# Closing sums of a mixture-of-experts block: a third token tile summed by TensorE in place of VectorE

**Profile.** The page is one execution under the profiler, slowest core; times in us unless marked ns, Lnnn a source line. Parts: engine busy times, 40 slices in busy tenths (PEclk is TensorE's granted clock), DMA queues, the critical chain, the costliest instruction groups (busy, mean ns, idle before and its releaser), DMA issues.

```text
span 1225.4 us, 16661 instructions
## 1 busy us (share of the span) xinstructions
PE 1165.9 (95%) x6191; PEld 921.4 (75%) x6193; DVE 909.8 (74%) x1163; ACT 738.3 (60%) x893; POOL 86.7 (7%) x138
## 2 busy tenths in 40 slices
PE   4999999999999998999889999999999999999986
PEld 3898899889889985888667667667777777767753
DVE  7446635744563667666789999999998888898987
ACT  7354445445444536232477777777777887777854
POOL 0020020101100000011200000000000000000050
PEclk9999999999999999999999999999999999999998
DMA  6255354444531005743599999999999999999976
GB/s 192 70 113 130 95 139 99 98 118 104 136 96 35 19 14 181 277 177 132 202 371 405 390 379 389 365 373 397 392 390 401 400 393 394 406 393 392 420 263 253
DMA packets 86099, 306.16 MB, mean 250 GB/s; under 512 B 14649, under 2 KB 39225, under 8 KB 61457
## 3 DMA queue, kind: packets, MB, share of 16 engines
q1 hardware_dynamic: 67680, 241.83, 52.1%
q0 software_dynamic: 11408, 39.07, 11.8%
q10 hardware_dynamic: 6944, 24.38, 5.9%
HBM read 253.58 MB, written 51.68 MB: 249 GB/s over the span
## 4 chain that ended last, share of the span: by engine, by line
PE 47%; DVE 6%; DMA 4%; ACT 2%; issue 1%; POOL 0%; ACTq 0%; DVEq 0%
PE banks L129 14%; PE banks L130 14%; PE banks L131 14%; DMA raw<-in_w_gate_dram 3%; DVE ring_l L1638 2%; ACT ring_h L1479 1%; PE banks L1752 1%; PE banks L1245 1%; PE banks L1790 1%; DMA xrows<-o_z,slot_of 1%; PE banks L1220 1%; DVE raw L1934 1%; PE banks L1979 1%; DVE m_xl L1642 0%; DVE raw L1924 0%
## 5 line engine op out<-in xcount | busy, mean ns | idle before, releaser
L1638 DVE TENSOR_TENSOR ring_l<-raw,ring_h 128x2048 fp32r<-128x2048 f32 x192 | 435.7, 2288 | 52.3 <-ACT ring_h L1479 50.9
L1479 ACT ACTIVATE ring_h<-raw 128x2048 fp32r<-128x2048 f32 x192 | 367.8, 1918 | 126.1 <-PE banks L131 93.1
L129 PE MATMUL banks<-ring_h,m_xh 128*96 128x512 f32 x520 | 208.5, 401 | 11.3 <-DVE m_xl L1642 11.0
L131 PE MATMUL banks<-ring_h,m_xl 128*96 128x512 f32 x520 | 205.1, 394 | 0.0
L130 PE MATMUL banks<-ring_l,m_xh 128*96 128x512 f32 x520 | 205.1, 394 | 0.0
L129 PEld LDWEIGHTS banks<-ring_h,m_xh 128*96 128x96 f32 x520 | 84.1, 162 | 50.2 <-DVE m_xl L1642 16.3
L131 PEld LDWEIGHTS banks<-ring_h,m_xl 128*96 128x96 f32 x520 | 84.2, 162 | 36.7
L143 PE MATMUL a_pj<-zh,a_wh 128*128 128x348 f32 (+1 forms) x416 | 109.6, 354 | 0.0
L143 PE MATMUL a_pj<-zl,a_wh 128*128 128x348 f32 (+1 forms) x416 | 109.4, 353 | 0.0
L130 PEld LDWEIGHTS banks<-ring_l,m_xh 128*96 128x96 f32 x520 | 84.3, 162 | 33.4
L143 PE MATMUL a_pj<-zh,a_wl 128*128 128x348 f32 (+1 forms) x416 | 107.8, 350 | 0.0
(11 more groups left out here) (303 smaller groups left out, 1995.6 us busy)
## 6 DMA issues: line engine op xcount, KB each, us to landing
raw<-in_w_gate_dram SPq DMA_DIRECT2D x64, 1024.0 KB, 11.2
raw<-in_w_up_dram SPq DMA_DIRECT2D x64, 1024.0 KB, 10.1
raw<-in_w_down_dram SPq DMA_DIRECT2D x64, 1024.0 KB, 11.1
xrows<-a_kl POOLq DMA_DIRECT2D x51, 256.0 KB, 4.9
a_raw<-in_w_in_dram SPq DMA_DIRECT2D x24, 512.0 KB, 3.9
yrows<-m_ys ACTq DMA_DIRECT2D x32, 384.0 KB, 7.0
m_xg<-xrows ACTq DMA_DIRECT2D x30, 384.0 KB, 8.1
yrows<-a_kl POOLq DMA_DIRECT2D x34, 256.0 KB, 4.9
```

The lines of the kernel that those rows point to most:

```text
L129: nc.tensor.matmul(out, xh, wh, start=first, stop=False)
L131: return nc.tensor.matmul(out, xl, wh, start=False, stop=last)
L1479: nc.scalar.activation(wh[s][:], raw[j][:], ACT.Copy).then_inc(S["w_hi"], 1)
L1638: nc.vector.tensor_tensor(wl[s][:], raw[j][:], wh[s][:].bitcast(F32), ALU.subtract).then_inc(S["w_lo"], 1)
```

**Old kernel.**

- median of 3 runs (lowest, highest): 1227.4 us (1227.16, 1228.2)
- the profiled execution: 1227.17 us
- its span: 1225.4 us
- TensorE matmul, VectorE, ScalarE, GpSimd busy: 95%, 74%, 60%, 7%
- mean granted clock of TensorE: 0.992 of full
- closing sums: from 1183.8 us

**Computes.**

```python
ybuf = lax.map(expert_block, (xbuf..., blk_e)).reshape(rows, d)
y = ybuf[dest] * sw[:, None]
ffn = jax.ops.segment_sum(y, stok, num_segments=n_tok)
...
h = h + ffn.reshape(bsz, L, D_MODEL)
out = rmsnorm(h, final_norm)
return out[:, N_META:]
```

**Change tried.** Tile 5 joins the tiles that TensorE sums wholly. `gathered(5)` and `add(5)` go from VectorE's list; `diag` has six matrices in place of four; the rest of tile 5 is computed behind the wait for its accumulator, then its own, then its spread. The line numbers behind the edit fall by two (L1966, L1973 and L1979 become L1964, L1971 and L1977).

```diff
-    BY_PE = (6, 7)
+    BY_PE = (5, 6, 7)
...
         add(1)
         finish(0)
         add(2)
-        gathered(5)
         finish(1)
         add(3)
         finish(2)
         add(4)
         finish(3)
-        add(5)
         for t in range(4, NT):
             finish(t)
...
-        rest(BY_PE[0])
+        rest(6)
...
             if 3 <= t <= 5:
                 pe.wait_ge(E["added"], t - 2)
-            if t == BY_PE[1]:
+            if t == 7:
                 pe.wait_ge(E["added"], 4)
+            if t in (5, 7):
                 rest(t)
             if t in BY_PE:
                 own(t)
```

**Estimate beforehand.** VectorE, then ScalarE, were taken to set the closing sums' end, TensorE 1.06 us ahead. Diagonals 0.42 + products 5.15 - slack 1.06 + handover 0.03 = +4.54 us, forecast 1231.8 us, range 1230.2 to 1233.8.

**After the run.** Run time stayed within half a per cent, up by 0.33%.

The changed kernel takes 1232.09 us (median of 9, 1230.49 to 1233.32) against 1227.9 us of the kernel before (9 runs beside it, 1226.17 to 1229.41): the ratio is 1.0033, with a 95% interval of 1.0023 to 1.0043. That is 4.2 us, 0.33%, slower. The prediction was 1231.8 us and +0.36%. Runs of one kernel spread by some 3 us here, more than the three shown ahead of the prediction did.

A forecast was written before the change was run, and what follows sets the result against it.

The forecast's parts named there:

- TensorE's slack of 1.06 us: End of the closing sums: TensorE's last matmul is over 1.06 us before ScalarE takes tile 7.
- Six products, 5.15 us: TensorE, tile 5's rest and own: twelve passes of 0.43 us in one unbroken row, adding 5.15 us.
- Two diagonals, +0.42 us: Front of VectorE's closing sums: two more diagonals make everything behind them on VectorE 0.42 us later.
- VectorE's saving worth nothing: VectorE's closing sums: 3.29 us saved, worth nothing since nothing behind it is released by VectorE any more.
- The end of the chain: Behind TensorE's last matmul: 0.03 us to ScalarE's square, 1.70 us from there to the last finish.
- the tail: Last copy out of 512 KB and its end: a change of -0.5 to +1.1 us, taken as 0.
- Rival 1, the clock: TensorE's closing sums: the clock falls once more, up to 2.0 us more, 1233 to 1233.9 us; chance 0.08.
- Rival 2, nearly free products: TensorE's new products: passes of 0.23 us give 1229.5 us, the page's figure 1228 us, no change; chance 0.05.
- Rival 3, VectorE's relief: Closing sums: TensorE is never late, the last finish starts 2.95 us earlier, 1224.4 us; chance 0.03.

The follow-up runs named there:

- e2: The changed kernel without the six TensorE products of tile 5, VectorE's list as in the change; 1226.84 us, 0.9993 of the kernel before.
- e9: The kernel before with VectorE's adds of tiles 3, 4 and 5 ahead of the finishes of tiles 2 and 3; 1228.65 us, ratio 1.0007.
- e1: The kernel before with six extra products on TensorE ahead of the spread of tile 5, VectorE's list unchanged; 1232.17 us, 1.0034 of the kernel before.
- e5: The changed kernel with 18 thrown-away matmuls in TensorE's pause ahead of the second low part; 1234.62 us, 1.0060 of the kernel before.
- e4: The changed kernel with tile 0 summed wholly by TensorE in place of tile 5; 1227.15 us, 0.9994 of the kernel before.
- e7: The changed kernel with tile 1 on TensorE in place of tile 5, all adds ahead of the finishes of tiles 2 to 7; 1226.33 us, ratio 0.9987.

**Why the prediction was right.**

- **TensorE's slack of 1.06 us** was the number on which it hung, and it held: e2 (-0.63 us with all the relief and none of the cost) and e9 (-1.04 us up to the last finish, from VectorE's order alone) both end at TensorE's last matmul.
- **Six products, 5.15 us, in a row behind the add of tile 2.** Twelve passes of 0.43 us: from the restart (1204.57) to own of tile 6 (1210.75) are 6.18 us, of which the spread of tile 5 was 1.04 before; 5.14 remain. e1 has the cost alone, 4.09 us against 4.1.
- **Two diagonals, +0.42 us.** The add of tile 2 starts 18.85 us behind the first diagonal, 18.45 before: 0.40.
- **VectorE's saving worth nothing.** Shown by e1 and e2 together: 4.09 - 0.63 is 3.5, not 4.5, but the two share the slack: the cost alone uses it up (5.15 - 1.06), the relief alone takes what is left of it (1.06 - 0.42). Together they are 5.15 + 0.42 - 1.06 + 0.03.
- **The end of the chain.** 0.02 us from TensorE to the square, 1.71 to the finish, 2.9 us for the last copy, where 0.03, 1.70 and 3.2 had been read. The shorter landing gained nothing: from the end of the last finish to the end of the span are 6.1 us in both traces, so the tail added 0, as it was taken.
- **Small misreadings.** The square of tile 5 was not visibly released by TensorE: it starts 0.03 us behind the spread and as close behind ScalarE's own work on tile 4, and its row names no wait. VectorE waits before the last four finishes, not three. The first product of the row starts 0.72 us behind TensorE's work before it (0.25 in the second trace), not 0.86. None of them is a term of the sum. What the prediction calls "the two diagonal products of tile 6" are four, as its own count of eight passes says.
- **Luck.** The trace agrees term by term, in both executions of the change. That the median came within 0.3 us of the forecast is partly chance: the two measurements of the change are 4.2 and 5.2 us above the kernel before.
- **Rival 1, the clock**, did not happen in either trace of the change: the granted clock is 1.00 from tile 5 on. e5 shows what it would have cost, as the same products lose 2.5 us to it. My bound of 2 us was a little low, and my reason (a longer long pause) was not the way in which it came about there: in e5 that pause was filled.
- **Rival 2, nearly free products**, is out by e1. So is, for this kernel's float32 operands, the reading of the Trainium skill's figure ("TensorE: Matmul & The Clock Gate", "Back-to-back issue gap") as the price of a product as the program writes it, an estimated 1.3 us for six: 0.86 us each were measured, four times as much. That section of the Trainium skill says nothing of float32 operands.
- **Rival 3, VectorE's relief**, is out by e2.

**What to carry to other kernels.**

Where three engines share the last microseconds, one that is only 1 us ahead of the bound, as TensorE here, becomes the bound with the first work that is moved to it: read the slack at the end of the chain before moving work, and count the whole row that stands behind the moved work's wait. Moving a tile cost 4.2 us where its products stood behind tile 4, and no time where they stood in a pause ahead of tile 0, so look for the pause, then for what the emptied engine meets next (here gathers that had not landed). After an edit at the end, look at the last transfer's landing, too.

**What the runs showed of the hardware that was not expected.**

- Filling a pause of 4.6 us so that the clock stays up made the trace 2.5 us longer: after pauses of 0.56 and 1.62 us the granted clock fell to half anyway, for nearly 7 us by the windows, at a place where it costs. In the kernels with the long pause left in, the clock was at half right behind it (0.50 from 1194.7 to 1199.6) where TensorE has time to spare, and pauses of 0.86, 0.72 and 0.25 us ahead of tile 5 brought no second low stretch. A pause of 2.80 us in e4 was followed by one (0.50 from 1205.0 to 1208.3, beginning 1.5 us behind the restart), pauses of 1.04 and 0.51 us in e7 by none. What decides was not settled.
- A copy out of 512 KB landed in 2.6 to 5.0 us in the traces of before, of the change, e1, e2 and e9. The last one took 2.9 us where it was issued 3.9 us or more behind the copy before it (the change twice, e1, e2), and where it was issued 1.6 us behind, 3.2 us in the kernel before and 4.4 in e9. What makes the difference was not settled.
- A float32 product with 512 columns shows as two passes, of 0.43 us each at the full clock and 0.9 us each at half of it (3.57 us for four in e5), whereas a matmul of the spread, whose operands are float32r in the kernel, shows as one, of 0.23 and 0.43 us.
